# Recurrent stage of a three-layer block: a head's two channel parts in separate temporaries, its decay formed inside ScalarE's exp and tanh

**Trace summary.** How to read it: one execution, slowest core, us unless ns; L and a number is a source line. 1 busy time by engine, 2 the same in 40 slices (tenths; PEclk the granted TensorE clock), 3 DMA queues, 4 the chain that set the end, 5 groups by cost and what they waited for, 6 DMA issues and landing times. The chain is left out here.

```text
span 3684.8 us, 39664 instructions
## 1 busy us (share of the span) xinstructions
PE 3417.0 (93%) x15717; PEld 2789.3 (76%) x15717; DVE 1748.2 (47%) x1813; ACT 774.2 (21%) x1130; POOL 1480.8 (40%) x723
## 2 busy tenths in 40 slices
PE   8999799999999989978999999998877999989898
PEld 6777677888888877766888888877765777767686
DVE  3444415332332366765333332368655566565542
ACT  4333323000000043334000000041111313122111
POOL 3111664434343453444343333357623232413265
PEclk9999999999999999989999999999988999999999
DMA  4110032111111231113111111142213110201133
GB/s 151 41 29 27 18 131 75 46 51 46 51 46 51 73 104 41 45 46 120 52 46 51 46 51 46 55 140 74 58 46 129 35 43 23 65 17 48 32 119 106
DMA packets 244364, 227.90 MB, mean 62 GB/s; under 512 B 8940, under 2 KB 206228, under 8 KB 244264
## 3 DMA queue, kind: packets, MB, share of 16 engines
q1 hardware_dynamic: 224496, 180.35, 16.4%
q10 hardware_dynamic: 19768, 46.19, 3.6%
HBM read 188.65 MB, written 33.64 MB: 60 GB/s over the span
## 5 line engine op out<-in xcount | busy, mean ns | idle before, releaser
L344 POOL TENSOR_TENSOR w_hi<-raw,one_col 128x1024 fp32r<-128x1024 f32 x275 | 549.6, 1998 | 1889.8 <-PE ps L358 1834.9
L356 PE MATMUL ps<-H_hi,w_hi 128*128 128x512 f32 x2720 | 1088.7, 400 | 63.9 <-ACT lru_T L1574 15.6
L358 PE MATMUL ps<-H_hi,w_lo 128*128 128x512 f32 x2720 | 1067.1, 392 | 0.0
L357 PE MATMUL ps<-H_lo,w_hi 128*128 128x512 f32 x2720 | 1066.5, 392 | 0.0
L346 POOL TENSOR_TENSOR w_lo<-raw,w_hi 128x1024 fp32r<-128x1024 f32 x275 | 689.8, 2508 | 21.6
L356 PEld LDWEIGHTS ps<-H_hi,w_hi 128*128 128x128 f32 x2720 | 516.0, 190 | 176.5 <-issue 24.5
L358 PEld LDWEIGHTS ps<-H_hi,w_lo 128*128 128x128 f32 x2720 | 514.6, 189 | 109.0
L357 PEld LDWEIGHTS ps<-H_lo,w_hi 128*128 128x128 f32 x2720 | 515.7, 190 | 101.7 <-issue 1.9
L358 PE MATMUL ps<-w_hi,ffn_f_lo 128*128 128x512 f32 x704 | 274.2, 389 | 0.0
L356 PE MATMUL ps<-w_hi,ffn_f_hi 128*128 128x512 f32 x704 | 274.1, 389 | 0.0
L357 PE MATMUL ps<-w_lo,ffn_f_hi 128*128 128x512 f32 x704 | 274.1, 389 | 0.0
(11 more groups left out here) (456 smaller groups left out, 4769.5 us busy)
## 6 DMA issues: line engine op xcount, KB each, us to landing
raw<-in_w_in SPq DMA_DIRECT2D x49, 512.0 KB
raw<-in_ffn_w_gate SPq DMA_DIRECT2D x44, 512.0 KB
raw<-in_ffn_w_up SPq DMA_DIRECT2D x44, 512.0 KB
raw<-in_ffn_w_down SPq DMA_DIRECT2D x44, 512.0 KB
b_X<-x_dram SPq DMA_DIRECT2D x24, 512.0 KB, 5.4
x_dram<-Y SPq DMA_DIRECT2D x24, 512.0 KB, 5.1
raw<-in_ev_w_in SPq DMA_DIRECT2D x17, 512.0 KB
x_dram<-Y ACTq DMA_DIRECT2D x16, 512.0 KB, 3.5
```

What stands on the lines that cost most here:

```text
L344: pool.tensor_tensor(w_hi[s][:, :n], raw[s][:, :n], one_col[:, :].broadcast_to([P, n]), ALU.mult).then_inc(split_hi, 1)
L356: pe.matmul(o, l_hi, r_hi, start=first, stop=False)
L357: pe.matmul(o, l_hi, r_lo, start=False, stop=False)
L358: return pe.matmul(o, l_lo, r_hi, start=False, stop=last)
```

**Timings so far.**

| | before |
|---|---|
| median of 3 runs | 3685.01 us (3683.83 to 3688.46) |
| the profiled execution's own time | 3686.61 us |
| its span | 3684.8 us |
| TensorE matmul busy | 3417.0 us, 93% |
| VectorE busy | 1748.2 us, 47% |
| ScalarE busy | 774.2 us, 21% |
| GpSimd busy | 1480.8 us, 40% |
| mean granted TensorE clock | 0.968 |

**Reference program.**

```python
def rg_lru(x, w_a, b_a, w_x, b_x, lam):          # per head: x @ w_a[h], x @ w_x[h]
    r = sigmoid(x @ w_a + b_a)
    i = sigmoid(x @ w_x + b_x)
    log_a = -8.0 * r * softplus(-lam)
    a = exp(log_a)
    b = sqrt(-expm1(2.0 * log_a)) * (i * x)
    # h_t = a_t * h_{t-1} + b_t along the 1024 tokens
def odd_mixer(h, ...):
    gate, xr = split(h @ w_in, 2)
    y = rg_lru(causal_depthwise_conv(xr, conv_w, conv_b), ...)
    return (gelu(gate) * y) @ w_out
```

**Change tried.** VectorE's multiplication that formed the decay's exponent is gone. ScalarE now computes exp and tanh of scale * t + scale directly from the gate's tanh t, with a new constant `decay2` beside `decay4`. Part 1 has temporaries of its own: T3 and the two halves of `xpad`, which the convolution no longer needs then. Both parts' gates and decays go ahead of both roots, and both scans ahead of both low parts.

```diff
+            o(e.tensor_scalar(decay2[:, :], p8[:, :], -2.0, None, ALU.mult))
...
+        A_, B_, C_ = (T0[:, :], T3[:, :]), (T1[:, :], xpad[:, 0, 3:]), (T2[:, :], xpad[:, 1, 3:])
...
         def act_chain(e, j, name, at, i):
+            e.wait_ge(s["gate_tanh"], 2 * j + 2)
+            e.wait_ge(s["out_ready"], 2 * j + 2)
+            e.wait_ge(s["gelu"], 2 * j + 2)
             for t in range(2):
                 c = bass.ds(2 * j + t, 1)
-                if t == 0:
-                    e.wait_ge(s["wax_part"], 3 * j + 1)
-                    e.wait_ge(s["gate_tanh"], 2 * j + 2)
-                    e.wait_ge(s["out_ready"], 2 * j + 2)
-                    e.wait_ge(s["gelu"], 2 * j + 2)
-                else:
-                    e.wait_ge(s["wax_part"], 3 * j + 3)
-                    e.wait_ge(s["out_ready"], 2 * j + 3)
-                e.activation(T[0][:, :], pair(t), ACT.Tanh, scale=0.5, bias=half_bias[:, c]).then_inc(s["gates_read"], 1)
+                e.wait_ge(s["wax_part"], 3 * j + 2 * t + 1)
+                e.activation(A_[t], pair(t), ACT.Tanh, scale=0.5, bias=half_bias[:, c]).then_inc(s["gates_read"], 1)
+                e.wait_ge(s["gates_read"], 4 * j + 2 * t + 1)
+                e.activation(C_[t], A_[t], ACT.Tanh, scale=decay2[:, c], bias=decay2[:, c]).then_inc(s["decay"], 1)
+                e.activation(A_[t], A_[t], ACT.Exp, scale=decay4[:, c], bias=decay4[:, c]).then_inc(s["decay"], 1)
                 if t == 0:
                     e.wait_ge(s["wax_part"], 3 * j + 2)
                 else:
                     e.wait_ge(multiplied, stream.number(name, at, i))
-                e.activation(T[1][:, :], pair(2 + t), ACT.Tanh, scale=0.5, bias=half_bias[:, bass.ds(8 + 2 * j + t, 1)]).then_inc(s["gates_read"], 1)
-                e.wait_ge(s["log_a"], 2 * j + t + 1)
-                e.activation(T[2][:, :], T[0][:, :], ACT.Exp).then_inc(s["decay"], 1)
-                e.activation(T[3][:, :], T[0][:, :], ACT.Tanh, scale=0.5).then_inc(s["decay"], 1)
-                e.wait_ge(s["decay"], 4 * j + 2 * t + 2)
-                e.activation(T[0][:, :], T[3][:, :], ACT.Sqrt, scale=-1.0).then_inc(s["root"], 1)
+                e.activation(B_[t], pair(2 + t), ACT.Tanh, scale=0.5, bias=half_bias[:, bass.ds(8 + 2 * j + t, 1)]).then_inc(s["gates_read"], 1)
+            e.wait_ge(s["decay"], 4 * j + 4)
+            for t in range(2):
+                e.activation(C_[t], C_[t], ACT.Sqrt, scale=-1.0).then_inc(s["root"], 1)
+            for t in range(2):
                 e.wait_ge(s["out_full"], 2 * j + t + 1)
-                e.activation(out_hi[:, t, :], T[0][:, :], ACT.Copy).then_inc(s["out_hi"], 1)
+                e.activation(out_hi[:, t, :], B_[t], ACT.Copy).then_inc(s["out_hi"], 1)
...
         def dve_chain(e, o, j):
-            for t in range(2):
-                c = decay4[:, bass.ds(2 * j + t, 1)]
-                e.wait_ge(s["gates_read"], 4 * j + 2 * t + 1)
-
-                e.tensor_scalar(T[0][:, :], T[0][:, :], c, c, ALU.mult, ALU.add).then_inc(s["log_a"], 1)
+            def open_(t):
                 e.wait_ge(s["gates_read"], 4 * j + 2 * t + 2)
-                o(e.scalar_tensor_tensor(T[1][:, :], T[1][:, :], 1.0, xc[:, t, :], ALU.add, ALU.mult))
-
-                e.wait_ge(s["decay"], 4 * j + 2 * t + 1)
-                o(e.scalar_tensor_tensor(T[1][:, :], T[2][:, :], 1.0, T[1][:, :], ALU.add, ALU.mult))
+                o(e.scalar_tensor_tensor(B_[t], B_[t], 1.0, xc[:, t, :], ALU.add, ALU.mult))
+                e.wait_ge(s["decay"], 4 * j + 2 * t + 2)
+                o(e.scalar_tensor_tensor(B_[t], A_[t], 1.0, B_[t], ALU.add, ALU.mult))
+
+            def scan(t):
                 e.wait_ge(s["root"], 2 * j + t + 1)
-                o(e.scalar_tensor_tensor(T[1][:, :], T[0][:, :], 0.5, T[1][:, :], ALU.mult, ALU.mult))
-                o(e.tensor_tensor_scan(T[3][:, :], T[2][:, :], T[1][:, :], 0.0, ALU.mult, ALU.add))
-                e.scalar_tensor_tensor(T[0][:, :], T[3][:, :], 0.5, G[:, t, :], ALU.mult, ALU.mult).then_inc(s["out_full"], 1)
+                o(e.scalar_tensor_tensor(B_[t], C_[t], 0.5, B_[t], ALU.mult, ALU.mult))
+                o(e.tensor_tensor_scan(C_[t], A_[t], B_[t], 0.0, ALU.mult, ALU.add))
+                e.scalar_tensor_tensor(B_[t], C_[t], 0.5, G[:, t, :], ALU.mult, ALU.mult).then_inc(s["out_full"], 1)
+
+            def low(t):
                 e.wait_ge(s["out_hi"], 2 * j + t + 1)
-                e.tensor_tensor(out_lo[:, t, :], T[0][:, :], f32(out_hi[:, t, :]), ALU.subtract).then_inc(s["out_ready"], 1)
-                e.wait_ge(s["out_ready"], 2 * j + t + 3)
+                e.tensor_tensor(out_lo[:, t, :], B_[t], f32(out_hi[:, t, :]), ALU.subtract).then_inc(s["out_ready"], 1)
+
+            open_(0)
+            open_(1)
+            scan(0)
+            scan(1)
+            low(0)
+            low(1)
+            e.wait_ge(s["out_ready"], 2 * j + 4)
```

More of the change, by code:

```diff
@@ L241, in block_program @@
     half_bias = fixed("half_bias", [P, 20])
-    decay4 = fixed("decay4", [P, 8])
+    decay4, decay2 = fixed("decay4", [P, 8]), fixed("decay2", [P, 8])
     rot_re, rot_im = fixed("rot_re", [P, POWERS, 16]), fixed("rot_im", [P, POWERS, 16])
@@ L1486, in lru @@
             *[(f"lru_T{n}", [P, S], F32) for n in range(4)])
-        names = ("x_read", "gate_sq", "gate_arg", "gate_tanh", "conv", "xc_hi", "xc_ready", "gates_read", "log_a", "decay",
+        names = ("x_read", "gate_sq", "gate_arg", "gate_tanh", "conv", "xc_hi", "xc_ready", "gates_read", "decay",
                  "root", "out_full", "out_hi", "out_ready", "y_added", "down_part", "wax_part")
```

**Effect.** The edit hardly moved the run time (-0.34%).

| | before | after |
|---|---|---|
| median of 7 runs each | 3686.1 us (3683.83 to 3688.46) | 3673.71 us (3669.91 to 3676.17) |
| the profiled execution's own time | 3686.61 us | 3675.42 us |
| its span | 3684.8 us | 3673.6 us |
| VectorE busy | 1748.2 us | 1755.1 us |
| ScalarE busy | 774.2 us | 766.6 us |

The ratio of after to before is 0.9966, interval 0.9954 to 0.9977: 12.4 us faster, where 27 were forecast, and 3673.7 lies above the range of 3650 to 3667. VectorE has eight operations less in this stage, of 0.8 to 2.1 us each, and is busy 7 us longer.

The account below looks back on a forecast made before the run. The prediction took TensorE to bound the recurrent stage. From 3685 us it subtracted 22 for the gate waits with their lower clock and 5 for the last wait, giving 3658 us, range 3650 to 3667.

Parts of the forecast that it names:

- What bounds the stage: Recurrent stage: TensorE bounds it, stopping only in three waits of 5.2 us for part 1's gate and one of 30.0 us.
- The waits for the gate go whole: Recurrent loop: TensorE's three waits for part 1's gate vanish with the lower clock behind them, about 7.3 us each, 22 us.
- The last wait gets 5 us shorter: Behind the last head: TensorE's 30.0 us wait for the output's low part shrinks by 5 us, range 2 to 9.
- the opening of part 1: Last chain, after part 1's second gate is read: VectorE's first work on part 1, about 5.6 us.
- scan 1: Last chain, behind scan 0 and its neighbours: VectorE's scan of part 1, 4.8 us.
- Scan 0: Last chain, behind part 1's opening: VectorE's scan of part 0 with its neighbours, 10 us.
- the low parts: End of the last chain: VectorE's work on the output's low parts, 2.5 us, ending near 1666 instead of 1671.
- The doubt that GpSimd would slow VectorE: At the last wait: GpSimd splits weights just then, and VectorE's scan takes 4.31 us beside it against 2.29 alone.
- Nothing behind the stage depends on it: Behind the recurrent stage: nothing depends on the stage's length, so the gain should last.
- The other way: Recurrent stage, pauses gone: TensorE's clock falls, 150 matmuls at half rate add 34 us, giving 3692 us; chance of slower 0.03.

**Why the prediction was wrong.**

The direction was right and the size was not: 12.4 us came of 27.

**The main cause.** TensorE passes the heads in a loop of three turns, each of four input chunks, two output chunks of the head before and one gate chunk. With the waits for the gate gone it reached the output chunks 7 to 8 us earlier in every turn, and there it met VectorE's work, whose chain behind the gates had not got shorter: new waits, and slower matmuls behind them, gave back 13.5 of about 22.7 us. The chain did not get shorter because VectorE's two-input operations and GpSimd's splitting of weights take turns. From the end of a head's gate chunk in the loop to its last low part it took 30.0 us before and 29.6 after; with GpSimd's splits cut to a sixteenth in both kernels it takes 22.5 and 16.4. So GpSimd's turns cost the old chain 7.5 us and the new one 13.2. Two things in the traces go with that: in the old chain GpSimd worked through 3.8 us in which VectorE stood idle for ScalarE, in the new one through 2 us at its start and none behind; and TensorE, further ahead now, frees a fourth chunk for splitting within the new chain, beside which two operations take 3.7 us more. No run separates the two. With the splits cut the changed kernel takes 3646.6 us instead of 3673.7, and TensorE runs all three turns of the loop without a gap; the kernel before takes 3651.7 us with the same cut.

**What bounds the stage: right until the change.** The three waits of 5.2 us for part 1's gate and the one of 30 us were read rightly as the losses that the change acts on, and the full windows as TensorE's bound. A third loss was left out: 6.7 us ahead of the first head's gate chunk. It stayed 6.7 in the changed kernel, so the sum does not suffer from it.

**The waits for the gate go whole, with their stretches of lower clock, 22 us: the waits went, the gain did not stay.** In the trace after, no wait for a gate is left. The price was also right: with the splits cut in both kernels three turns last 228.7 and 228.5 us, and the full kernel before needs 251.4, so about 22.7 us is what its waits cost. The step that failed is the silent one that TensorE, once let go, would meet nothing else in the turn. It did. Counted from the gate chunk, TensorE reached the output chunks after 43.3 us instead of 50.2 to 51.3. The chain of the head before ended as late as ever, and behind that chain stand the convolution of the next head, the squares of its gate and the additions to Y, whose banks the output chunks need. In the old trace the third output product began 3.5 to 4.5 us behind the square that it needs, and the second output chunk 1 to 2 us behind its addition, less than the 7 to 8 us by which TensorE was now early. These are the two lines of the first turn before, ScalarE's square and the matmul that needs it (timeline):

```profile
1441.74 1.02 ACT L1558 ACTIVATE lru_T<-ps 128x1024 f32<-128x1024 f32 x1
...
1447.08 0.39 PE L356 MATMUL ps<-w_hi,lru_out_hi 128*128 128x512 f32 x1
```

In the changed kernel TensorE waited for ScalarE's squares, 3.4 us in all, and for the additions to Y, 5.1 us. The three turns last 242.1 us, 13.5 over the 228.5 without splits; the waits are 8.5 of them. Of the remaining 5.0, about 3.2 are sixteen matmuls at the lower clock behind two of the waits, 0.43 us apart instead of 0.22, and the rest lies in the starts behind the six waits. The loop gained 9.3 us. That the path runs over VectorE is shown by leaving out two of the convolution's four taps in the changed kernel: the new waits vanish with the splits in full and the chain as long as before, the three turns last 228.6 us, and the kernel takes 3650.0 us.

**The last wait gets 5 us shorter: right in size.** It fell from 30.0 to 25.9 us. The terms that were off cancelled in part: the opening of part 1 (its two operations ahead of the scans) took 4.5 us instead of 5.6, and scan 1 (part 1's recurrence) with its neighbours 6.9 instead of 4.8, since its first operation still ran beside a split (3.36 us instead of 1.2). Scan 0 with its neighbours took 9.8 of the 10 expected, the low parts 2.4 of 2.5. The doubt that GpSimd would slow VectorE was put there, at the last wait: with the splits cut in both kernels this wait is 22.7 and 16.6 us, so the change shortens it by 6.1 us without them and by 4.1 with them. The same doubt was not carried to the loop, where the new chain meets four chunks' splits (issued from 1550.3, 1554.6, 1561.2 and 1572.1 us) and not three. There the chain's length did not seem to matter, since no wait in the old trace ended on what it releases.

**Nothing behind the stage depends on it: stands, within the scatter.** From TensorE's restart behind the last wait to the end, the span took 3.1 us longer in this one trace (2016.2 us against 2013.1), and two other kernels with the same code there took 2011.9 and 2016.5 us.

**The other way, that the clock falls in long busy stretches: did not happen.** With the splits cut, TensorE was busy for 76.5 of 76.5 us in each turn of the changed kernel, and the granted clock was 1.00 in all three. Where it fell, to 0.51 in two stretches of 3.4 us in the changed kernel's loop, TensorE had just waited.

**Which part of the change paid.** The exponent's move into ScalarE, put alone into the old kernel, gave 3687.4 us against 3686.8, ratio 1.0003 (0.9993 to 1.0012). So the gain comes from the interleaving of the two parts with their separate temporaries, or needs it. That interleaving with VectorE's multiplication kept was not tried.

**What to carry to other kernels.**

When a wait is taken away, list the other waits that the same engine passes later in that turn and how much slack each has in the old trace; a wait with no entry in the table of waits can be one that the old wait hid. Where VectorE's two-input operations run beside GpSimd's, count both: here ten operations of 14.4 us alone took 27.5 us. Taking VectorE's idle time out of such a chain can gain little while GpSimd's work stays beside it: the same change shortened the chain by 6.1 us with the splits cut and by 0.4 us with them. Cutting one engine's work in both kernels is a cheap way to see whether a restructuring removes a cost or only moves it.

**What the runs showed of the hardware.**

- A VectorE tensor_scalar of 0.81 us took 9.78 us in the first head of the changed kernel, and 9.77 before. It was issued at 1357.36 us beside a split that ended at 1359.7; GpSimd's memset of Y, issued 2.3 us later than the tensor_scalar, ran to 1366.6, and the tensor_scalar ended at 1367.14, 0.6 us behind it (its timeline):

```profile
1357.36 9.78 DVE L1592 TENSOR_SCALAR lru_xc<-lru_xpad,par 128x1024 f32<-128x1024 f32 x1
...
1359.63 6.96 POOL L1655 MEMSET Y<- 128x8192 f32 x1
```

  By these times the memset, which reads nothing, held up a tensor_scalar that had been issued before it. It lies on the path to the first head's gate chunk, where TensorE waits 6.7 us before and after. In the changed kernel with two of the convolution's taps left out the tensor_scalar took 2.88 us instead and the wait was gone, but there the convolution is shorter too; moving the memset alone was not tried.
- ScalarE's exp and tanh went from 1.06 and 1.05 us to 1.23 and 1.25 us when scale and bias became per-partition columns, 0.17 and 0.20 us more. The Trainium skill, "ScalarE: Activation LUTs", section "What ACT_TABLE_LOAD costs", gives about 93 ns for each such operand; two of them make 0.19 us as an estimate, and the trace agrees within 0.02 us.
- Temporaries that begin three elements into a row cost VectorE nothing: its operations on the halves of xpad took 1.23 us and the scan 2.29 us, as in the aligned ones, when GpSimd did not split.
